# A three-stage decoder-layer kernel: a new order of first-stage takes, a third pair of split tiles in the second stage, and eight product steps issued over each of the two stage changes

## Chip, cores, metric

One Trainium2 chip, all 8 cores. Each core runs the same program on its own 256 of the 2048 tokens, and computes keys, values and recurrent state for the whole sequence by itself: nothing is exchanged between cores while the program runs. The metric is device time in microseconds (us) of the slowest core.

## What is computed

One layer with three causal token mixers on one modulated, normalised input. Cut to what matters:

```python
h = standardize(x) * (1 + scale) + shift            # scale, shift, gate from c @ w_mod
(q_a,k_a,v_a,z_a, q_b,f_b,i_b,z_b, pre_c,post_c,u_c,z_c, g_a,g_b,g_c) = split(h @ w_in)
o_a = stick_breaking(q_a, k_a, v_a)                 # 8 heads x 64, all earlier tokens
o_b = hgrn2(silu(q_b), f_b, i_b)                    # 4 heads x 128, state carried on
o_b = rmsnorm(o_b) * norm_w
y_c = post_c * conv3(pre_c * u_c) * silu(z_c)
merged = sigmoid(g_a)*((o_a*silu(z_a)) @ Wa) + sigmoid(g_b)*((o_b*silu(z_b)) @ Wb) + sigmoid(g_c)*(y_c @ Wc)
out = standardize(alpha * x + (1 + gate) * (merged @ w_out)) * ln_g + ln_b
```

## The kernel before

Everything is float32 in three matmul passes. A weight **unit** (1024 rows by 256 columns) comes from HBM in two pieces of 512 KB into `raw` tiles (`load_piece`, on SP's queue). ScalarE (ACT) rounds each piece into a `hi` tile (`split_high`, L67-70), and VectorE (DVE) or GpSimd (POOL) subtracts that into a `lo` tile (`split_low`, L73-77). A product **step** is three matmuls (`three_passes`, L80-85): hi by hi, hi by lo, lo by hi. There are two pairs of hi and lo tiles, and unit i uses pair i % 2, so its split can start only when unit i-2 is used up.

Each stage (`stage`, in `build`) is a block of five engine programs, written out by hand with semaphores, and ends in a barrier of all engines. On an engine the order is the program's order: what waits there holds up all behind it.

**Stage 1, `prefix`.** Tokens are in five chunks `c` (512, 512, 512, 256, and the core's own 256). ACT and DVE normalise x tiles (`statistics`, `variance`, `roots`, `invert`, `normalise`, in groups 0 to 5), TensorE (PE) transposes them (`turn_x`, L345) inside a product given by `TURN_IN`, ACT modulates (`modulate`, L479-484), and DVE forms the low part (`low_part`, L684-687). PE then works through 104 products: 20 of keys `k` (numbers 0 to 19), 32 of values `v`, and twice 10 of the forget gate `f` and 16 of the input `i`. There are four PSUM banks: product n needs that of n-4 to be taken. ACT takes a product into `ev[n % 2]` (`take`, L513-522), DVE writes the low half there (`take_low`, L696-699), and ACT's queue stores it to HBM one product later (`store`, L532-542). `free_buffer` (L485-503) is what a take waits for: for values and the 256-wide keys a buffer has two places, so a take waits for the store of four products before. But the two kinds lay the places out differently, so at the change from keys to values a take also waits for the store of product n-2. From an `f` product DVE and POOL make decayed keys, PE turns them (`turn_keys`, L354) and ACT copies them (`take_keys`, L551), both two products later; the take that reuses that half buffer waits for the turn. `add_state` (L370) multiplies them with an `i` product.

**Stage 2, `mixers`.** 16 units of 16 steps (`B_UNITS`), each into one of two accumulators; unit i starts only when unit i-2 is taken (`unit_taken`). Between steps PE runs the recurrence: `diagonal` at step 40, then seven `level`s, 14 steps apart (L1007), for which DVE (`operands`, `place_part`, `join`) and POOL (`join`) prepare. At the first step of unit i ACT takes the sigmoid of unit i-1, then splits unit i+1; DVE takes and splits likewise. POOL makes the low part of each unit's second piece up to unit 9, from unit 10 on DVE does. DVE waits for two small parameters (`par_loaded`) ahead of its first step. SP's queue loads `f`, `v`, the parameters, then pieces 4, 5, 6 and on. Mixer outputs are split into `y_bc` as they appear (`high_y`, `low_y`).

**Stage 3, `attention_and_output`.** 64 attention slots, with the merge gates, the branch and the output products woven in. The first `BEFORE = 8` steps of its first unit run ahead of slot 0.

Of the kernel before, what the change touches and what calls it, by code (L numbers as in the profile page):

```python
# [25 lines left out]
P = 128  # L26
# [40 lines left out]
def split_high(nc, w, place, unit, piece):  # L67

    cols = slice(piece * PIECE, (piece + 1) * PIECE)
    return nc.scalar.activation(w["hi"][unit % 2][:, cols], w["raw"][place][:], ACT.Copy)  # L70


def split_low(w, place, unit, piece, engine):  # L73

    cols = slice(piece * PIECE, (piece + 1) * PIECE)
    return engine.tensor_tensor(w["lo"][unit % 2][:, cols], w["raw"][place][:], w["hi"][unit % 2][:, cols].bitcast(F32),  # L76
                                ALU.subtract)
# [62 lines left out]
I_PRE = [n for n in range(NPROD) if PRODUCTS[n][0] == "i" and PRODUCTS[n][3] < NTP]  # L140
DMAS = [{"k": 2, "v": 1, "f": int(c == NC - 1), "i": int(c >= NTP)}[kind] for kind, _, _, c in PRODUCTS]
# [12 lines left out]
def stored_by(n):  # L154

    return 16 * sum(DMAS[m] for m in range(n + 1) if place(m) == place(n))


def prefix(nc, sem, g, w, par, x, w_all, w_mod, scr):
    with ExitStack() as ctx:  # L160
# [33 lines left out]
        acc = [ps(f"acc{i}", [P, 512]) for i in range(NACC)]  # L194
# [40 lines left out]
        def key_cols(n):  # L235
            width = CHUNKS[PRODUCTS[n][3]][1]
            at = width * (place(n) // 2)
            return slice(at, at + width)
# [89 lines left out]
        def _(pe):  # L328
# [89 lines left out]
            for n in range(WB + 2, NPROD):  # L418
# [5 lines left out]
                if keys < len(F_PRE) and F_PRE[keys] <= n - 2:  # L424
                    turn_keys(keys)
                    keys += 1
                if states < len(I_PRE) and I_PRE[states] <= n - 1:
                    add_state(states)
                    states += 1
            add_state(states)  # L430

        @block.scalar
        def _(act):
# [53 lines left out]
            def free_buffer(n):  # L487
# [3 lines left out]
                if pairs and PRODUCTS[n][0] != PRODUCTS[n - 2][0]:  # L491
                    act.wait_ge(stored[place(n - 2)], stored_by(n - 2))
# [11 lines left out]
            def take(n):  # L504
# [6 lines left out]
                if kind == "k":  # L511
                    width = CHUNKS[c][1]
                    ins = nc.scalar.activation(e[:, 0, key_cols(n)].bitcast(F32R), a[:, 0:width], ACT.Copy)  # L513
# [11 lines left out]
            def store(n):  # L525
                kind, u, b, c = PRODUCTS[n]
                e, s = ev[n % 2], stored[place(n)]
                if kind == "k":
                    act.wait_ge(low_taken, n + 1)
                    at, width = CHUNKS[c]  # L530
                    for part in range(2):
                        nc.scalar.dma_start(scr["k"][part, b * P:(b + 1) * P, at:at + width], e[:, part, key_cols(n)]).then_inc(s, 16)  # L532
# [43 lines left out]
            for n in range(NPROD):  # L576
# [6 lines left out]
                if n in MODULATE_AT:  # L583
                    store(n - 1)
                    for k in range(KD):
                        modulate(MODULATE_AT[n], k)
                if n == WB:
                    roots(3)
                    normalise(3)
                if n == N_KEYS + 2:  # L590
                    lower_bound()
# [9 lines left out]
                if keys < len(F_PRE) and F_PRE[keys] <= n - 2:  # L601
# [7 lines left out]
        def _(dve):  # L609
# [80 lines left out]
            def take_low(n):  # L690
# [3 lines left out]
                if kind == "k":  # L694
                    width = CHUNKS[c][1]
                    ins = nc.vector.tensor_tensor(e[:, 1, key_cols(n)], a[:, 0:width], e[:, 0, key_cols(n)], ALU.subtract)  # L696
# [68 lines left out]
            for n in range(NPROD):  # L765
# [15 lines left out]
                if kind in "kv":  # L781
                    if kind == "k" and b < 2 and c == LAST_PRE - 1:
                        statistics(4 + b)
                        variance(4 + b)
                        invert(4 + b)
# [100 lines left out]
LATE_UNITS = 10  # L886
H_TURN, H_STATE, H_OUT, H_MEAN = (H_LEVEL[-1] + n for n in (12, 18, 28, 38))


def mixers(nc, sem, g, w, par, w_all, scr):  # L890

    with ExitStack() as ctx:
# [19 lines left out]
        even_raw = dict(w, raw=[sb(f"raw{i}", [P, PIECE]) for i in range(2)])  # L912
        taps, norm_w = sb("taps", [P, TAPS, WB]), sb("norm_w", [P, 1])
        acc = [ps(f"acc{i}", [P, 2, 512]) for i in range(2)]
# [30 lines left out]
        def raw_of(i):  # L945

            return w if i % 2 else even_raw

        @block.sync
        def _(sp):  # L950
# [6 lines left out]

            sp.dma_start(f[:], scr["f"]).then_inc(hg_loaded, 16)
# [3 lines left out]
            load_piece(4)  # L962
            load_piece(5)
# [1050 lines left out]
```

## Time and profile before

| | us |
|---|---|
| median of 3 runs (803.29 to 805.97) | 804.72 |
| the profiled execution | 802.96 |
| its span, on the slowest core (core 0) | 801.3 |
| spans of the 8 cores | 791.1 to 801.3 |
| core 0: PE busy | 747.6 (93%) |
| core 0: DVE, ACT, POOL busy | 444.6 (55%), 334.5 (42%), 224.3 (28%) |

Some 1.7 us of the execution lie outside the span. Stage 1 of core 0 lasts until about 447, stage 2 from 448.6 to 569, and stage 3 from there. PE is busy nearly throughout, so what can be saved is its idle stretches and the time in which it runs at the lower of its two clock levels. A timeline row gives start, duration, engine, line and operation; in brackets stands how long the engine was idle before it, and what released it.

### The profile page before, as it was taken

The page shows a single profiled execution, that of the slowest core. Times are in us where ns is not written, and L with a number is a line of the kernel's source. Part 1 is how long each engine was busy: PE and PEld are TensorE (multiplying, and loading weights), DVE is VectorE, ACT ScalarE, POOL GpSimd, SP SyncE. Part 2 cuts the span into 40 slices and gives each one's busy share as a digit, 9 for nine tenths or more (in the row PEclk, how much of TensorE's full clock was granted, in tenths as well). Part 3 has the DMA queues.
Part 4 walks back from the last instruction along what each step waited for, and adds up shares of the span by engine and source line. Part 5 has one row for each costly group of instructions (what it writes and reads, how often), then busy time and mean ns, then how long its engine had stood idle before and what let it go on. Part 6 is the DMA issues. An engine that isn't in the chain of part 4 may idle for free. (4 is left out here: it accounts for less than half of the span.)

```text
span 801.3 us, 13563 instructions; the slowest of 8 cores (791.1 to 801.3 us)
## 1 busy us (share of the span) xinstructions
PE 747.6 (93%) x5476; PEld 702.0 (88%) x5476; DVE 444.6 (55%) x636; ACT 334.5 (42%) x549; POOL 224.3 (28%) x231
## 2 busy tenths in 40 slices
PE   3769999899999999999999899998899999999995
PEld 2557779899999889998899899998899999999995
DVE  5787463143234330023400189959687987898587
ACT  5465644222112131121311232444587777777441
POOL 0000021202102120011300355401376767697120
PEclk9999999999999999999999999999999999999998
DMA  8993643664423010010010558494477595683572
GB/s 252 329 310 90 157 124 120 198 212 146 169 80 93 1 60 7 1 66 1 16 51 2 161 158 222 125 246 143 133 182 191 144 231 147 185 214 103 158 198 118
DMA packets 52720, 111.01 MB, mean 139 GB/s; under 512 B 4913, under 2 KB 26417, under 8 KB 51634
## 3 DMA queue, kind: packets, MB, share of 16 engines
q1 hardware_dynamic: 38832, 90.22, 39.4%
q10 hardware_dynamic: 13826, 19.93, 8.1%
q8 instruction: 43, 0.70, 0.4%
q14 instruction: 19, 0.16, 0.1%
HBM read 89.16 MB, written 18.87 MB: 135 GB/s over the span
## 5 line engine op out<-in xcount | busy, mean ns | idle before, releaser
L84 PE MATMUL a_acc<-w_hi,a_hp_hi 128*128 128x256 f32 x448 | 129.6, 289 | 2.7 <-DVE a_ev L699 2.7
L84 PE MATMUL a_acc<-w_lo,a_hp_hi 128*128 128x256 f32 x448 | 127.2, 284 | 0.0
L84 PE MATMUL a_acc<-w_hi,a_hp_lo 128*128 128x256 f32 x448 | 127.2, 284 | 0.0
L76 POOL TENSOR_TENSOR w_lo<-w_raw,w_hi 128x1024 fp32r<-128x1024 f32 x25 | 61.1, 2443 | 170.3 <-ACT w_hi L70 170.3
L84 PE MATMUL a_acc<-a_hp_hi,w_hi 128*128 128x512 f32 (+1 forms) x256 | 99.1, 387 | 6.8 <-DVE a_hp_lo L684 6.5
L84 PE MATMUL a_acc<-a_hp_lo,w_hi 128*128 128x512 f32 (+1 forms) x256 | 95.0, 371 | 0.0
L84 PE MATMUL a_acc<-a_hp_hi,w_lo 128*128 128x512 f32 (+1 forms) x256 | 95.0, 371 | 0.0
L84 PEld LDWEIGHTS a_acc<-w_hi,a_hp_hi 128*128 128x128 f32 x448 | 85.5, 191 | 3.1 <-DVE a_ev L699 3.1
L1911 POOL TENSOR_TENSOR c_hit<-c_hit,c_left 128x512 f32<-128x512 f32 (+1 forms) x64 | 75.3, 1179 | 43.8 <-DVE c_left L1780 42.3
L84 PEld LDWEIGHTS a_acc<-w_lo,a_hp_hi 128*128 128x128 f32 x448 | 85.3, 190 | 0.0
L84 PEld LDWEIGHTS a_acc<-w_hi,a_hp_lo 128*128 128x128 f32 x448 | 85.2, 190 | 0.0
L84 PE MATMUL b_acc<-ho_hi,w_hi 128*128 128x256 f32 (+1 forms) x256 | 75.0, 293 | 4.9 <-DVE w_lo L76 2.9
L70 ACT ACTIVATE w_hi<-w_raw 128x1024 fp32r<-128x1024 f32 x66 | 67.7, 1054 | 27.0 <-PE b_acc L84 13.9
L84 PE MATMUL b_acc<-ho_hi,w_lo 128*128 128x256 f32 (+1 forms) x256 | 73.8, 288 | 0.0
L84 PE MATMUL b_acc<-ho_lo,w_hi 128*128 128x256 f32 (+1 forms) x256 | 73.5, 287 | 0.0
L1780 DVE TENSOR_TENSOR_SCAN c_left<-c_z,c_left,c_hit 128x512 f32<-128x512 f32 x48 | 61.4, 1279 | 20.3 <-ACT c_z L1693 15.4
L76 DVE TENSOR_TENSOR w_lo<-w_raw,w_hi 128x1024 fp32r<-128x1024 f32 x41 | 62.1, 1524 | 17.4 <-ACT w_hi L70 17.0
L84 PEld LDWEIGHTS a_acc<-a_hp_hi,w_hi 128*128 128x128 f32 x256 | 48.9, 191 | 15.4 <-DVE a_hp_lo L684 6.5
L804 DVE COPY state<-a_st 128x128 f32<-128x128 f32 x4 | 1.0, 286 | 103.6 <-PE a_st L370 103.6
L84 PE MATMUL c_acc<-ho_hi,w_hi 128*128 128x256 f32 x192 | 54.4, 283 | 2.4 <-PEq L1957 2.4
L84 PEld LDWEIGHTS a_acc<-a_hp_hi,w_lo 128*128 128x128 f32 x256 | 48.9, 191 | 8.7
L84 PEld LDWEIGHTS a_acc<-a_hp_lo,w_hi 128*128 128x128 f32 x256 | 49.1, 192 | 6.9
(262 smaller groups left out, 1886.8 us busy)
## 6 DMA issues: line engine op xcount, KB each, us to landing
w_raw<-in_w_all SPq DMA_DIRECT2D x66, 512.0 KB, 5.5
a_wm<-in_w_mod SPq DMA_DIRECT2D x16, 512.0 KB, 17.5
values<-a_ev ACTq DMA_DIRECT2D x32, 256.0 KB, 2.3
b_raw<-in_w_all SPq DMA_DIRECT2D x16, 512.0 KB, 4.2
a_arena<-in_x SPq DMA_DIRECT2D x12, 512.0 KB, 8.1
keys<-a_ev ACTq DMA_DIRECT2D x24, 256.0 KB, 3.8
a_arena<-in_w_mod SPq DMA_DIRECT2D x8, 512.0 KB, 5.1
k_hl<-keys SPq DMA_DIRECT2D x8, 512.0 KB, 8.1
```

The costliest lines, as they stand in the source:

```text
L70: return nc.scalar.activation(w["hi"][unit % 2][:, cols], w["raw"][place][:], ACT.Copy)
L76: return engine.tensor_tensor(w["lo"][unit % 2][:, cols], w["raw"][place][:], w["hi"][unit % 2][:, cols].bitcast(F32), ALU.subtract)
L84: mm = nc.tensor.matmul(out, a, b, start=start and n == 0, stop=stop and n == 2)
L804: nc.vector.tensor_copy(state[:, 2 * b + hd, :], st_ps[hd][:, 0:P]).then_inc(state_done, 1)
L1780: nc.vector.tensor_tensor_scan(to[:, 0:width][:, ::-1], miss[:, 0:width][:, ::-1], hit[u % HITS][:, 0:width][:, ::-1], start, ALU.mult, AL ...
L1911: nc.gpsimd.tensor_tensor(hit[u % HITS][:, 0:width], hit[u % HITS][:, 0:width], to[:, 1:width + 1], ALU.mult).then_inc(a_done, 1)
```

## The change

- Stage 1: 256-wide keys lie in `ev` as values do, one place each, and `free_buffer` no longer waits for the store of n-2 at the change of kinds. At product 4 ACT takes and stores before `roots(3)` and `normalise(3)`. The last two groups of tiles are both normalised before product 8 is taken (they stood behind the takes of 8 and 9). The last decayed keys of each pair of heads are turned and copied three products after theirs, not two.
- Stage change 1 to 2: `acc0` is one PSUM tensor of two banks for the whole kernel. PE computes eight steps of the second stage's first unit at the end of the first stage, four on either side of the last `add_state`.
- Stage 2: a third pair of split tiles, in the memory of `y_bc`. Units 4 to 14 are split one unit earlier; unit 2 at step 17 and unit 3 at step 25; unit 16 at step 233 instead of 241. Pieces 4 and 5 are loaded ahead of `f` and `v`. `par_loaded` is awaited in `convolve`. The mixer outputs are split into `y_bc` at steps 242 to 250, in whole tiles.
- Stage change 2 to 3: PE computes the eight steps of the third stage's first unit at the end of the second stage.

```diff
+def keys_due(i):
+    return F_PRE[i] + (3 if i % (2 * LAST_PRE + 2) == 2 * LAST_PRE + 1 else 2)
+AHEAD = 8
+def own_step(nc, out, w, unit, k, cols, g):
+    wk = [w[part][unit % 2][:].rearrange("p (k n) -> p k n", k=KD)[:, k, cols] for part in ("hi", "lo")]
+    own = slice(HALO, HALO + OWN)
+    return three_passes(nc, out, *wk, g["ho_hi"][:, k, own], g["ho_lo"][:, k, own], k == 0, k == KD - 1)
...
+        def key_part(n, part):
+            if CHUNKS[PRODUCTS[n][3]][1] <= 256:
+                return ev[n % 2][:, place(n) // 2, part * 256:(part + 1) * 256]
+            return ev[n % 2][:, part, :]
...
-                if keys < len(F_PRE) and F_PRE[keys] <= n - 2:
+                if keys < len(F_PRE) and keys_due(keys) <= n:
                     turn_keys(keys)
...
+            pe.wait_ge(taken, NPROD - NACC + 1)
+            for place in range(2):
+                pe.wait_ge(w_lo_done[place], len(A_UNITS) + 1)
+            ahead(range(AHEAD // 2))
             add_state(states)
+            ahead(range(AHEAD // 2, AHEAD))
...
-                if pairs and PRODUCTS[n][0] != PRODUCTS[n - 2][0]:
-                    act.wait_ge(stored[place(n - 2)], stored_by(n - 2))
...
+                if kind == "k" and b == 0 and c == LAST_PRE - 1:
+                    for s in (4, 5):
+                        roots(s)
+                        normalise(s)
+                take(n)
+                if n > 2 and n not in MODULATE_AT:
+                    store(n - 1)
                 if n == WB:
                     roots(3)
                     normalise(3)
-                take(n)
-                if n > 2 and n not in MODULATE_AT:
-                    store(n - 1)
-                if kind == "k" and b < 2 and c == LAST_PRE - 1:
-                    roots(4 + b)
-                    normalise(4 + b)
...
+PAIR = [i % 3 for i in range(len(B_UNITS) - 1)] + [1, 0]
+SPLIT_AT = {STEPS * (i - 2) + 1: i for i in range(2, len(B_UNITS) - 1)}
+SPLIT_AT = {n: i for n, i in SPLIT_AT.items() if i > 3}
+SPLIT_AT.update({STEPS + 1: 2, STEPS + 9: 3})
+SPLIT_AT.update({STEPS * (len(B_UNITS) - 2) + 1: len(B_UNITS) - 1, STEPS * (len(B_UNITS) - 2) + 9: len(B_UNITS)})
...
+            load_piece(4)
+            load_piece(5)
             sp.dma_start(f[:], scr["f"]).then_inc(hg_loaded, 16)
             sp.dma_start(v[:], scr["i"]).then_inc(hg_loaded, 16)
...
-            load_piece(4)
-            load_piece(5)
...
-                step(n)
+                if n >= AHEAD:
+                    step(n)
+            pe.wait_ge(unit_taken, len(B_UNITS) - 1)
+            for piece in range(2):
+                pe.wait_ge(w_lo_done[piece], len(B_UNITS))
+            for k_ in range(AHEAD):
+                own_step(nc, acc[0][:, 0, 0:OWN], w, len(B_UNITS), k_, slice(0, P), g)
...
-                    after(act, unit_done, i - 1)
+                    after(act, unit_done, 1 + max([m for m in range(i) if PAIR[m] == PAIR[i]], default=-1))
...
-                if r == 1 and 1 <= i < len(B_UNITS):
-                    split(i + 1)
+                if n in SPLIT_AT:
+                    split(SPLIT_AT[n])
...
+                if n == END_UNIT + 2:
+                    act.wait_ge(unit_done, len(B_UNITS) - 1)
                     act.wait_ge(yb_done, 1)
-                    high_y(0, yb, slice(0, HG))
+                    high_y(0, yb)
                     act.wait_ge(unit_taken, position(U_POST + 1) + 1)
-                    high_y(1, yc, slice(2, WB))
+                    high_y(1, yc)
...
-BEFORE = 8
+BEFORE = AHEAD
...
-                if n == 0:
-                    for s in range(BEFORE):
-                        step(s)
```

DVE's `statistics`, `variance` and `invert` of the last two groups move like ACT's half, and DVE and POOL split by the same `SPLIT_AT`.

## Rows read from the trace of the kernel before

**Rows 1.** The view of the cores, slowest: span, mean granted clock of TensorE.

```profile
core 0: 801.3 us, clock 0.987
```

**Rows 2.** PE's timeline: the first instruction behind each long idle stretch.

```profile
87.89 0.33 PE L345 MATMUL a_tp<-ident,a_arena 128*128 128x128 f32 x1 [1.80 <-DVE a_hp_lo L684]
...
160.55 0.39 PE L84 MATMUL a_acc<-w_hi,a_hp_hi 128*128 128x256 f32 x1 [2.56 <-DVE a_ev L699]
...
293.75 0.33 PE L354 MATMUL a_tp<-ident,a_ev 128*128 128x128 f32 x1 [1.09 <-POOL a_ev L849]
...
302.39 0.58 PE L370 MATMUL a_st<-a_ev,a_arena 128*128 128x128 f32 x1 [2.28 <-ACT a_ev L522]
...
448.59 0.36 PE L84 MATMUL b_acc<-ho_hi,w_hi 128*128 128x256 f32 x1 [1.97 <-PEq L1957]
...
554.43 0.35 PE L84 MATMUL b_acc<-ho_hi,w_hi 128*128 128x256 f32 x1 [2.59 <-DVE w_lo L76]
...
570.00 0.36 PE L84 MATMUL c_acc<-ho_hi,w_hi 128*128 128x256 f32 x1 [2.40 <-PEq L1957]
```

**Rows 3.** ACT's timeline: takes 4 and 5, in stage 1.

```profile
81.08 0.57 ACT L513 ACTIVATE a_ev<-a_acc 128x512 fp32r<-128x512 f32 x1
83.50 0.60 ACT L513 ACTIVATE a_ev<-a_acc 128x512 fp32r<-128x512 f32 x1 [1.84 <-DMA keys<-a_ev]
```

**Rows 4.** ACT's timeline: the takes of the first two value products.

```profile
153.77 0.47 ACT L516 ACTIVATE a_ev<-a_acc,mask 128x256 fp32r<-128x256 f32 x1 [2.43 <-DMA keys<-a_ev]
...
159.51 0.47 ACT L516 ACTIVATE a_ev<-a_acc,mask 128x256 fp32r<-128x256 f32 x1 [5.26 <-DMA keys<-a_ev]
```

**Rows 5.** Window, core 3 then 5: us, busy PE, PEld, DVE, ACT, POOL, clock, DMA, GB/s.

```profile
155.00:170.00 15.00, 15.00 (x129) 15.00 (x128) 5.10 (x10) 2.86 (x6) 0.00 (x0) 1.00 0.70 235
...
155.00:170.00 15.00, 12.13 (x102) 12.14 (x103) 6.21 (x16) 5.04 (x10) 0.00 (x0) 1.00 0.63 199
```

**Rows 6.** Timelines of SP and ACT: a weight load, and takes 63, 64, 65.

```profile
292.78 0.80 SPq L278 DMA_DIRECT2D w_raw<-in_w_all  x2
...
294.51 0.47 ACT L522 ACTIVATE a_ev<-a_acc,mask 128x256 f32<-128x256 f32 x1 [3.63 <-PE a_tp L354]
...
301.87 0.47 ACT L522 ACTIVATE a_ev<-a_acc,mask 128x256 f32<-128x256 f32 x1 [6.36 <-DMA inputs<-a_ev]
...
303.89 0.47 ACT L522 ACTIVATE a_ev<-a_acc,mask 128x256 f32<-128x256 f32 x1 [1.55 <-DMA inputs<-a_ev]
```

**Rows 7.** Windows of core 0 behind its idle stretches; columns as in Rows 5.

```profile
448.59:453.00 4.41, 4.41 (x24) 4.41 (x25) 1.23 (x1) 1.98 (x2) 3.44 (x4) 0.61 0.67 157
...
555.00:556.00 1.00, 1.00 (x6) 1.00 (x6) 1.00 (x2) 0.00 (x0) 0.00 (x0) 0.50 0.70 127
...
570.00:572.90 2.90, 2.90 (x24) 2.90 (x25) 2.11 (x7) 1.98 (x2) 1.52 (x4) 1.00 0.03 6
```

**Rows 8.** Timelines of ACT and DVE in the first units of stage 2.

```profile
458.06 1.06 ACT L70 ACTIVATE w_hi<-b_raw 128x1024 fp32r<-128x1024 f32 x1 [0.21 <-DMA b_raw<-in_w_all]
...
462.49 0.69 DVE L1134 TENSOR_TENSOR b_q<-b_acc,b_sig 128x512 f32<-128x512 f32 x1 [3.38 <-ACT b_sig L1072]
...
464.50 2.85 DVE L1207 TENSOR_TENSOR b_k_left<-b_k,b_suf 128x512 f32<-128x512 f32 x1
```

**Rows 9.** Timelines of DVE and PE at the fifth level.

```profile
496.93 0.68 DVE L1209 TENSOR_TENSOR b_q_right<-b_q,b_f 128x512 f32<-128x512 f32 x1
...
498.39 0.33 PE L1007 MATMUL b_s<-b_q_right,b_k_left 128*128 128x64 f32 x2
```

**Rows 10.** Timelines of DVE and POOL in the last units of stage 2.

```profile
552.53 0.63 DVE L1134 TENSOR_TENSOR b_pre<-b_acc,b_sig 128x512 f32<-128x512 f32 x1
...
557.72 2.39 POOL L1300 TENSOR_TENSOR y_bc<-b_yb,y_bc 128x1024 fp32r<-128x1024 f32 x1 [40.53 <-ACT y_bc L1091]
...
568.33 0.69 DVE L1134 TENSOR_TENSOR za<-b_acc,b_sig 128x512 f32<-128x512 f32 x1 [2.47 <-ACT b_sig L1072]
```

More of the change, by code:

```diff
@@ L193, in prefix @@
         lbt = sb("lbt", [P, 4, HG])
-        acc = [ps(f"acc{i}", [P, 512]) for i in range(NACC)]
+        acc = [g["acc0"][:, 512 * i:512 * i + 512] for i in range(2)] + [ps(f"acc{i}", [P, 512])[:] for i in range(2, NACC)]
         tp = [ps(f"tp{i}", [P, 512]) for i in range(2)]
@@ L600, in _ @@
                         split(j)
-                if keys < len(F_PRE) and F_PRE[keys] <= n - 2:
+                if keys < len(F_PRE) and keys_due(keys) <= n:
                     take_keys(keys)
@@ L781, in _ @@
                 if kind in "kv":
[L782 to L785, printed above, removed]
+                    if kind == "k" and b == 0 and c == LAST_PRE - 1:
+                        for s in (4, 5):
+                            statistics(s)
+                            variance(s)
+                            invert(s)
                     take_low(n)
@@ L910, in mixers @@
         ones, eps, tables = sb("ones", [P, P]), sb("eps", [P, 1]), sb("tables", [P, 1])
-        even_raw = dict(w, raw=[sb(f"raw{i}", [P, PIECE]) for i in range(2)])
+        third = {part: g["y_bc"][:, 2 * n:2 * n + 2].rearrange("p a b t -> p (a b t)") for n, part in enumerate(("hi", "lo"))}
+        three = {part: [t[:] for t in w[part]] + [third[part]] for part in ("hi", "lo")}
+        odd_raw = dict(three, raw=w["raw"])
+        even_raw = dict(three, raw=[sb(f"raw{i}", [P, PIECE]) for i in range(2)])
         taps, norm_w = sb("taps", [P, TAPS, WB]), sb("norm_w", [P, 1])
-        acc = [ps(f"acc{i}", [P, 2, 512]) for i in range(2)]
+        acc = [g["acc0"][:].rearrange("p (b t) -> p b t", b=2), ps("acc1", [P, 2, 512])]
         s_ps = ps("s", [P, 2, 512])
@@ L1088, in move_queries, with high_y @@
                                                 ).then_inc(q_moved, 16)
-            def high_y(n, tile, cols):
-                nc.scalar.activation(y_bc[:, 2 * n, cols, :], tile[:, cols, :], ACT.Copy).then_inc(y_hi_done, 1)
+            def high_y(n, tile):
+                nc.scalar.activation(y_bc[:, 2 * n], tile[:], ACT.Copy).then_inc(y_hi_done, 1)
             split(1)
@@ L1318, in _ @@
                 nc.gpsimd.memset(k_left[i][:], 0.0).then_inc(set_up, 1)
+            split(2)
             pool.wait_ge(hg_loaded, 32)
             nc.gpsimd.tensor_scalar(k[:], f[:], -1.0, 1.0, ALU.mult, ALU.add).then_inc(prepared, 1)
-            split(2)
-            for n in range(B_STEPS + STEPS):
-                i, r = divmod(n, STEPS)
-                if r == 1 and 1 < i < LATE_UNITS - 1:
-                    split(i + 1)
+            for n in range(B_STEPS):
+                if n in SPLIT_AT and 2 < SPLIT_AT[n] < LATE_UNITS:
+                    split(SPLIT_AT[n])
                 if n == H_DIAG + 2:
@@ L1443, in attention_and_output @@
         o_ps, y_ps = ps("o", [P, OWN]), ps("y", [P, OWN])
-        acc = [ps(f"acc{i}", [P, 2, OWN]) for i in range(2)]
+        acc = [g["acc0"][:, 512 * i:512 * i + 512].rearrange("p (b t) -> p b t", b=2) for i in range(2)]
         ident, gate1, y_bc, ho_hi, ho_lo = (g[n] for n in ("ident", "gate1", "y_bc", "ho_hi", "ho_lo"))
```

76 lines of the change are left out of this document (33 added, 43 removed).

## The prediction

> **What bounds the kernel now.** The page's first part comes first: TensorE (PE) is busy for 93% of the span of the slowest core [rows 1], no other engine for more than 55%. So I read PE's timeline for the instructions behind its idle stretches, and for each stretch the timeline of the engine that ended it. Behind the start-up, which the change leaves alone, the idle stretches that it touches are those of [rows 2]: 1.80 us ahead of a turn of x, 2.56 in the first values, 1.09 ahead of turned keys, 2.28 ahead of an `add_state`, 1.97 and 2.40 at the stage changes, and 2.59 late in stage 2. The second thing is the granted clock. Behind the idle at 554.43 the granted clock stood at 0.50, that is at 1.2 GHz of the two levels of 1.2 and 2.4. The 24 matmuls of the first eight steps of a stage took 4.41 us behind the first stage change, at a mean of 0.61, and 2.90 behind the second, at 1.00 throughout [rows 7]: 0.12 each at the full level, and a fall of the clock costs 4.41 - 2.90 = 1.5 us. The idle ahead of them was 1.97 us where the clock fell and 2.40 where it stood [rows 2], so idle of 2 us does not settle whether it falls.
>
> The sum is made for core 0 of the profiled execution, 802.96 us, which is 1.8 under the median; a gain in it is carried over to the median.
>
> **Stage 1, take 4 ahead of normalising.** Take 5 waited for the store of product 3, which stands behind take 4, and take 4 stood behind `normalise(3)` [rows 3]. Now that store leaves some 5 us earlier, and take 5 runs when ACT is through, at 81.08 + 0.57 = 81.65 instead of 83.50: 1.85 earlier, and with it store 5 and the modulation for which PE idled 1.80. Normalising both last groups ahead of take 8 makes takes 8 and 9 later, and store 7, low part 9 and the next modulation stand behind them; what was hidden by three products on PE may show. Bounds of the whole: 0 and 1.85. I take **1.6**, near the row, with a little given back.
>
> **Stage 1, first values.** Take 20 waited 2.43 us for the store of product 18, and take 21 5.26 us for that of 19, issued only behind take 20 [rows 4]. PE idled 2.56 for it, as product 25 needs take 21. Without the waits take 22 is the first that needs store 18 (there at 153.77), and take 23 needs store 19, there by 159.5 at the latest; PE wants take 23 for product 27, two products of 2.9 us behind 25, at about 163.7. So nothing new is late: **2.56**, lower bound 0. This is not on every core: core 3 was busy for all 15 us of that window, core 5 for 12.13 [rows 5].
>
> **Stage 1, keys turned a product later.** The turn at 293.75 no longer stops PE: +1.09, per pair of heads. But take 63 waits for this turn, the store of product 62 follows take 63, take 64 waits for its landing, and the first `add_state` for take 64. Take 64 came 7.36 us after take 63, beside a weight load issued at 292.78; take 65 came 2.02 us after take 64, with no load beside it [rows 6]. Now the turn comes at 293.75 - 1.09 + 2.9 = 295.6 and take 63 at 296.3; PE reaches `add_state` at about 300.1 - 1.1 = 299.0 and must find take 64 half a us before. So a landing of over 2.2 us stops PE. Between the two rows the wait is 0 to 5.2 us. I take it that the landing is tied to the end of the load, so that `add_state` starts at 302.39 as before: 0 in the first pair. In the second, where `add_state` did not wait before, I take half of the 1.09: **0.5** in all. Best case 1.09 + 2.28 + 1.09 = 4.4; worst case a landing that takes 7.36 from the later issue in both pairs, -1.8 - 4.1 = -5.9.
> The Trainium skill (DMA: Bandwidth & Descriptors, Queues, rings and completion order) says that each DMA engine alternates between the queues by packets, and that a completion count lands only after every earlier write of that engine, across its queues. By that rule the landing stays with the load's, which is what I took; without it the store would land after 2.02 us and the term would be 4.4, a rival below.
>
> **Stage change 1 to 2.** PE ended at 448.59 - 1.97 = 446.6 and started step 8 at 453.0, 4.41 us into the stage [rows 7]. Now it issues the eight steps (2.9 us) in stage 1, its short waits for the last takes fall under four of them (some 0.3 us, an estimate; bounds 0 and the whole barrier's 1.0), and it ends at about 446.6 + 2.9 - 0.3 = 449.2. The barrier then costs PE between 1.0 us (568.33 + 0.69 to 570.00 at the other change [rows 2, 10]) and 1.97: step 8 at 450.2 to 451.2, and I take 450.4, **+2.6**. If the clock falls behind the shorter idle too, 1.5 less.
>
> **Head of stage 2, what is moved past what.** Pieces 4 and 5 land ahead of `f` and `v` now, and awaiting the parameters in `convolve` keeps DVE's first take from waiting for them at the end of that queue: nothing, as long as that edit is there. But ACT now splits unit 3 at step 25, ahead of the sigmoid of unit 1 (step 33), and that split waits for pieces 6 and 7. Piece 5, the fourth transfer of 512 KB, landed at 458.06, 9.5 us into the stage [rows 8]; the fifth and sixth should land near 10.4 and 11.5. Then split 1.06, sigmoid 0.6, DVE's take 0.69: unit 1 is taken at 13.9. PE, eight steps ahead and at full clock, has `diagonal` at 2.9 + 5.7 + 0.3 + 2.9 = 11.8 and waits for that take: 2.1 us, bounds 0 and 3; with pieces landing a little faster in the new order 1.6. PE comes closer to DVE as well: DVE's first `k_left` (464.50, 15.9 us into the stage) moves by about 1 us only, `diagonal` by over 2, and at the fifth level DVE was ready at 496.93 + 0.68, 0.78 ahead of PE [rows 8, 9]. That gives 0.5 of waiting. Together **-2.1**.
>
> **Third pair.** At 554.43 unit 14 waited for its split behind DVE's backlog. Now it is split a unit earlier, but the unit also needs unit 12 taken, in DVE's order at 552.53 + 0.63 = 553.2 [rows 10]. So the idle does not go, it shrinks: +1.3. The clock fell there [rows 7]; it fell behind 2.59 and 1.97 us and stood behind 2.40 [rows 2, 7]; 2.59 - 1.3 leaves 1.3, less than any of these, and I take it to stand: +1.5. **2.8**, bounds 0 and 4.1. The whole-tile splits into `y_bc` (POOL's 2.39 [rows 10], the like on ACT and DVE) run under unit 15 and the eight steps behind it; without that cover they would cost up to 4 us.
> The same row pair bears on the engines' ports: `k_left`, with two inputs in SBUF, took 2.85 us with a POOL split beside it, and `q_right`, the same size, 0.68 alone [rows 8, 9]. The Trainium skill (SBUF — State Buffer, Who interferes with whom) calls the pair of ports that VectorE and GpSimd share an exclusive lock, with the loser blocked for a whole instruction. Splits keep their place in a unit, so I count the same number of blocked operations; the last rival counts more.
>
> **Stage change 2 to 3.** PE ended at 570.00 - 2.40 = 567.6 and started step 8 at 572.9 [rows 2, 7], 5.3 us on. Now 2.9 and a barrier between 1.0 and 1.97, say 1.3, make 4.2, less what slot 0 found ready under the eight steps (ACT's split, POOL's mask): 0 to 2.9, I take 0.7. **+0.4**.
>
> **Sum.** 1.6 + 2.56 + 0.5 + 2.6 - 2.1 + 2.8 + 0.4 = 8.4 us: 794.6 for the profiled execution and **796.3** for the median.
>
> **Rivals.** (1) *The new waits take more*: keys in both pairs land 7.36 us after the later issue (0.5 becomes -5.9 at worst, and about -2.5 if half of that), the head waits its 3 us (-0.9) and its wait ends in a fall of the clock (-1.5): 8.4 - 3.0 - 2.4 = 3.0, so 801.7. For it: the row of 7.36. Against it: that row is of one pair in one core. (2) *The waits do not come*: stores land in 2.02 us (4.4 for 0.5) and pieces 6 and 7 in time (0 for -2.1): 8.4 + 3.9 + 2.1 = 14.4, so 790.3. Against it: the rows of both places show loaded queues [rows 6, 8]. (3) *Not what it says*: the eight steps only wait earlier for the stage's last takes and splits, both changes give nothing, and the slowest core is one like core 3, without the idle in the values; the clock falls at unit 14 as before: 8.4 - 2.6 - 0.4 - 2.56 - 1.5 = 1.3, so 803.4. (4) *Slower, by the port lock in stage 2*: each further `k_left` or `join` of DVE caught beside a POOL operation costs 2.85 - 0.68 = 2.17 us of a chain that led PE by 0.78 [rows 8, 9]. Five caught use up the 8.4 (10.85 - 0.78 = 10.1); with six, 12.2 come off it, and it is 3.8 us slower: 808.5. The skill's rule in the paragraph on the third pair is the mechanism. Against it: one split per unit, as before.
>
> **Chances.** My sum 0.55, (1) 0.17, (2) 0.16, (3) 0.06, (4) 0.06. A measurement of this kernel tells about 0.3%, 2.4 us, from no change: faster by more 0.87, within it 0.07, slower 0.06. The range leaves out a good half of (2) below and (3), (4) and part of (1) above: 790.5 to 801.5.
>
> **What would show it.** In PE's timeline of after: no idle at the turn of chunk 2 nor in the values; none at `turn_keys`, but a wait for ACT's `a_ev` at the first `add_state` of each pair; 24 `acc0` matmuls ahead of each stage change and an idle of 1.0 to 1.5 us behind them, clock 1.00 behind both; a wait at `diagonal` for the take of unit 1, with ACT's `w_hi` released by a DMA before it; at unit 14 an idle near 1.3 to 1.8 us released by DVE's take, not by `w_lo`. The forecast is wrong if the clock falls behind the changes all the same, if the landings at the keys are far from the load's end, or if more `k_left` or `join` take over 2 us than in the kernel before.

## The result and the profile after

The changed kernel takes 802.66 us in the median of 21 runs, the kernel before 806.61 in 21 runs beside them (804.72 in the three known ahead of the prediction). The ratio is 0.9949, with a 95% interval of 0.993 to 0.9968: **4.1 us faster** (2.6 to 5.6), where 8.4 were forecast. The median lies above the range of 790.5 to 801.5; 804.72 x 0.9949 = 800.6 would lie in its upper end. The sign was right and the size twice what came.

The view of the cores, and the page's first part for the slowest:

```profile
core 0: 796.0 us, clock 0.990
core 1: 788.5 us, clock 0.989
...
core 3: 798.9 us, clock 0.985
```

```profile
PE 748.4 (94%) x5476; PEld 702.4 (88%) x5476; DVE 443.0 (55%) x636; ACT 334.0 (42%) x548; POOL 223.5 (28%) x230
```

Core 0, for which the sum was made, went from 801.3 to 796.0 (5.3 less); the slowest core is now core 3. So a gain on one core does not carry over whole to a maximum over eight. In some executions, whatever the kernel, two or more cores run most of stage 1 at a lower granted clock and take some 13 to 15 us longer; the ratios leave out executions that this made clearly longer, and the first stretch of e7 and e13 is read without such cores. PE's timeline of core 0 of the changed kernel, at the places of [rows 2]:

```profile
116.19 0.44 PE L364 MATMUL a_tp<-ident,a_arena 128*128 128x128 f32 x2 [2.91 <-DVE state L715]
...
300.03 0.71 PE L389 MATMUL a_st<-a_ev,a_arena 128*128 128x128 f32 x4 [1.59 <-ACT a_ev L549]
...
445.64 0.36 PE L85 MATMUL acc<-ho_hi,w_hi 128*128 128x256 f32 x1 [1.21 <-PEq L1989]
...
460.55 0.68 PE L1037 MATMUL b_s<-b_q,b_k 128*128 128x128 f32 x4 [2.82 <-DVE b_q L1178]
...
547.98 0.38 PE L85 MATMUL acc<-ho_hi,y_bc 128*128 128x256 f32 x1 [0.39 <-DVE b_pre L1178]
...
563.45 0.41 PE L1621 MATMUL c_z<-k_hl,q_hl 128*128 128x384 f32 x1 [0.95 <-PEq L1989]
564.35 0.33 PE L1626 MATMUL c_z<-c_later,c_ident_r 128*128 128x128 f32 x1 [0.48 <-POOL c_later L1931]
...
580.89 0.39 PE L1647 MATMUL c_o<-c_aT_hi,v_hl 128*128 128x256 f32 x1 [2.00 <-DVE c_aT_lo L1819]
```

The 1.80, 2.56 and 1.09 of [rows 2] are gone, the idle stretches at both changes are down from 1.97 and 2.40 to 1.21 and 0.95, and the one at unit 14 from 2.59 to 0.39. Four are new or longer: the next turn of x (2.91; it was 1.37), the diagonal (2.82), POOL's mask (0.48), and the first weighted values of stage 3 (2.00).

One core is not enough to weigh this, so I cut every core's PE timeline at the same instructions in all kernels (the start of the first product, of the first turned keys, of the last but one `add_state`, of the last `level`, of the first scores `c_z`, and the end of PE's work) and took the mean of the eight cores. The last but one `add_state` is used as the last one has four more steps ahead of it in the changed kernel. (The last two of the 28 calls, which followed each other at once before, are counted as one here, so the last but one starts at 441.85 on core 0 before and at 437.20 in the changed kernel.)

| us, mean of 8 cores | before | changed | changed again (e15) | forecast for the changed |
|---|---|---|---|---|
| first product to turned keys | 232.1 | 229.8 | 230.3 | -4.2 |
| turned keys to last but one `add_state` | 182.4 | 181.8 | 182.1 | -0.5 |
| from there to the last `level` | 70.7 | 72.8 | 74.0 | -0.5 |
| last `level` to first scores | 60.9 | 56.2 | 56.1 | -3.2 |
| first scores to end | 220.6 | 222.9 | 222.1 | 0 |

The differences sum to -3.2 for the first profile and to -2.1 for e15. The gain in the second half of stage 2 is larger than forecast; the head of stage 2 and stage 3 lose what was to be nothing.

The **head of stage 2** on core 3, PE's timeline, windows on the diagonal in the changed kernel and (second fence) in the kernel before, and ACT's timeline:

```profile
454.52 0.39 PE L85 MATMUL acc<-ho_hi,y_bc 128*128 128x256 f32 x1 [0.82 <-POOL y_bc L78]
...
459.92 0.57 PE L1037 MATMUL b_s<-b_q,b_k 128*128 128x128 f32 x3 [3.70 <-DVE b_q L1178]
...
459.92:463.43 3.51, 3.51 (x22) 3.51 (x23) 3.48 (x2) 1.06 (x1) 3.37 (x2) 0.70 0.70 237
```

```profile
452.71:454.50 1.79, 1.79 (x19) 1.79 (x18) 1.79 (x2) 0.00 (x0) 1.79 (x1) 1.00 0.54 206
```

```profile
449.37 1.06 ACT L71 ACTIVATE y_bc<-b_raw 128x1024 fp32r<-128x1024 f32 x1 [2.54 <-DMA b_raw<-in_w_all]
450.94 1.06 ACT L71 ACTIVATE y_bc<-b_raw 128x1024 fp32r<-128x1024 f32 x1 [0.52 <-DMA b_raw<-in_w_all]
456.16 1.06 ACT L71 ACTIVATE w_hi<-w_raw 128x1024 fp32r<-128x1024 f32 x1 [4.15 <-DMA w_raw<-in_w_all]
457.43 1.06 ACT L71 ACTIVATE w_hi<-w_raw 128x1024 fp32r<-128x1024 f32 x1 [0.21 <-DMA w_raw<-in_w_all]
458.39 0.58 ACT L1118 ACTIVATE b_sig<-b_acc 128x512 f32<-128x512 f32 x1
```

ACT stands 4.15 us at the landing of piece 6, then splits unit 3, and only then takes the sigmoid of unit 1, for which the diagonal waits. That is the queue that the prediction named, on all eight cores, with 2.25 to 3.70 us of idle; three cores also wait 0.6 to 0.9 for unit 2's low part. Behind the wait the clock fell on seven of eight cores (0.70 as the mean of 3.5 us on core 3, where it was 1.00 before), so the diagonal and what follows took 1.7 us more (8.5 instead of 6.8 to the first level, on most of them).

**Stage 3** on core 3: ACT's and SP's timelines behind the second change.

```profile
567.28 2.58 SPq L1570 DMA_DIRECT2D w_raw<-in_w_all  x2
...
573.86 1.06 ACT L71 ACTIVATE w_hi<-w_raw 128x1024 fp32r<-128x1024 f32 x1
577.28 1.06 ACT L71 ACTIVATE w_hi<-w_raw 128x1024 fp32r<-128x1024 f32 x1 [0.88 <-DMA w_raw<-in_w_all]
```

The load of this unit is issued 567.28 - 564.96 = 2.3 us behind the first scores, and ACT comes to its split at 8.9 us. On core 0 of the kernel before (SP's and ACT's timelines) it was issued 2.3 us into the stage and split 11.0 us in, as the eight steps lay ahead of the scores:

```profile
572.32 2.58 SPq L1535 DMA_DIRECT2D w_raw<-in_w_all  x2
...
580.99 1.05 ACT L70 ACTIVATE w_hi<-w_raw 128x1024 fp32r<-128x1024 f32 x1
```

Two us of grace for the landing are gone.

### The profile page after: what moved, and what is told of

It reads as the page before. It is cut to its first block and busy times, and to the rows that moved or that the text cites. A ratio compares the mean times of both kernels' runs of the same rounds, so it can differ in the third digit from the quotient of the medians.

```text
span 798.9 us, 13562 instructions; the slowest of 8 cores (788.5 to 798.9 us)
## 1 busy us (share of the span) xinstructions
PE 748.4 (94%) x5476; PEld 702.4 (88%) x5476; DVE 443.0 (55%) x636; ACT 334.0 (42%) x548; POOL 223.5 (28%) x230
## 5 line engine op out<-in xcount | busy, mean ns | idle before, releaser
L85 PE MATMUL acc<-ho_hi,w_hi 128*128 128x256 f32 (+1 forms) x304 | 86.8, 286 | 1.2 <-PEq L1989 1.2
L85 PE MATMUL acc<-ho_hi,w_lo 128*128 128x256 f32 (+1 forms) x304 | 86.2, 284 | 0.0
L85 PE MATMUL acc<-ho_lo,w_hi 128*128 128x256 f32 (+1 forms) x304 | 86.0, 283 | 0.0
L78 DVE TENSOR_TENSOR w_lo<-w_raw,w_hi 128x1024 fp32r<-128x1024 f32 x38 | 56.2, 1487 | 27.2 <-ACT w_hi L71 26.9
L85 PE MATMUL acc<-w_hi,a_hp_hi 128*128 128x256 f32 x240 | 68.9, 287 | 0.0
L85 PE MATMUL acc<-w_hi,a_hp_lo 128*128 128x256 f32 x240 | 67.8, 283 | 0.0
L85 PE MATMUL acc<-w_lo,a_hp_hi 128*128 128x256 f32 x240 | 67.8, 283 | 0.0
L85 PE MATMUL a_acc<-w_hi,a_hp_hi 128*128 128x256 f32 x208 | 59.9, 288 | 0.0
L85 PEld LDWEIGHTS acc<-ho_lo,w_hi 128*128 128x128 f32 x304 | 58.0, 191 | 1.8
L85 PE MATMUL a_acc<-w_lo,a_hp_hi 128*128 128x256 f32 x208 | 58.8, 283 | 0.0
L85 PE MATMUL a_acc<-w_hi,a_hp_lo 128*128 128x256 f32 x208 | 58.8, 283 | 0.0
```

The costliest lines, as they stand in the source:

```text
L78: return engine.tensor_tensor(w["lo"][pair][:, cols], w["raw"][place][:], w["hi"][pair][:, cols].bitcast(F32), ALU.subtract)
L85: mm = nc.tensor.matmul(out, a, b, start=start and n == 0, stop=stop and n == 2)
```

## The experiments

All are edits of the changed kernel. Where a time is given, its ratio is to the kernel before on the same chip.

**e1: the sigmoid of unit 1 ahead of the split of unit 3.**

```diff
-SPLIT_AT.update({STEPS + 1: 2, STEPS + 9: 3})
+SPLIT_AT.update({STEPS + 1: 2, 2 * STEPS + 1: 3, 2 * STEPS + 13: 4})
```

> The changed kernel, but unit 3 is split at step 33, behind the sigmoid and the take of unit 1 (not at step 25, ahead of them), and unit 4 at step 45 (not 33). Theory: the wait at the diagonal (2.25 to 3.70 us on all cores of the changed kernel) is ScalarE standing at the landing of piece 6 with the sigmoid of unit 1 behind it, and the low clock behind that wait (diagonal of 3.46 us where it took 1.75) comes from it. Then the wait goes on all cores, the clock stands, diagonal to first level is 6.8 us again on all cores, and the kernel is some 4.3 us faster than the changed one (0.6 to 2.7 from the wait and 1.6 from the clock), about 1.1% below the kernel before. Rival: the diagonal also waits for keys (POOL) or parameters of its own, or the DVE backlog only moves to the first levels: then 0 to 1 us.

Measured 0.9964 (0.9928 to 1.0), not the 1.1% that the theory wanted, and by the clock not to be told from the changed kernel. The wait at the diagonal is gone on seven cores (0.47 on one), no clock fell behind it, and the first level comes 6.8 us behind the diagonal on those seven: the cause of the wait is shown. But of the 4.1 us saved up to the first level (32.0 to 27.9) 2.3 are lost again in the levels, 43.1 us instead of 40.8. DVE's and POOL's timelines and PE's second level, core 0:

```profile
455.34 0.68 DVE L1252 TENSOR_TENSOR b_k_left<-b_k,b_suf 128x512 f32<-128x512 f32 x1
455.95 2.89 DVE L1254 TENSOR_TENSOR b_q_right<-b_q,b_f 128x512 f32<-128x512 f32 x1
...
460.28 2.83 DVE L1263 TENSOR_TENSOR b_f<-b_f 128x512 f32<-128x512 f32 x1 [0.30 <-POOL b_suf L1348]
463.04 1.21 DVE L78 TENSOR_TENSOR w_lo<-b_raw,w_hi 128x1024 fp32r<-128x1024 f32 x1
464.77 3.09 DVE L78 TENSOR_TENSOR y_bc<-w_raw,y_bc 128x1024 fp32r<-128x1024 f32 x1
467.78 0.68 DVE L1252 TENSOR_TENSOR b_k_left<-b_k,b_suf 128x512 f32<-128x512 f32 x1
```

```profile
455.52 2.77 POOL L78 TENSOR_TENSOR w_lo<-w_raw,w_hi 128x1024 fp32r<-128x1024 f32 x1 [2.44 <-ACT w_hi L71]
...
460.20 2.36 POOL L78 TENSOR_TENSOR w_lo<-b_raw,w_hi 128x1024 fp32r<-128x1024 f32 x1
464.37 2.40 POOL L78 TENSOR_TENSOR y_bc<-w_raw,y_bc 128x1024 fp32r<-128x1024 f32 x1 [1.81 <-ACT y_bc L71]
```

```profile
469.16 0.41 PE L1046 MATMUL b_s<-b_q_right,b_k_left 128*128 128x64 f32 x2 [1.24 <-DVE b_k_left L1252]
```

Three splits lie on DVE within 14 us (454.20 to 467.86), and POOL's three fall on DVE's operations: 2.89, 2.83 and 3.09 us where 0.68, 0.69 and 1.21 are seen alone. The second `k_left` starts 12.4 us behind the first. So in the first levels PE waits for DVE's chain (1.24 us ahead of the second): the price of rival (4), at another place than I had it.

**e2: the eight steps over the first change undone** (no `ahead` in stage 1, `step(n)` for all n in stage 2).

> The changed kernel with the first eight steps of stage 2 issued in stage 2 again, as before; all else as changed. Theory: PE reaches the diagonal 2.9 us later and finds unit 1 taken, so that nothing of the eight steps' gain of 2.7 us is missed: last add_state to diagonal takes 19.4 us as in the kernel before (20.2 in the changed one), and the clock falls behind the stage change and not behind the diagonal. The whole is 0 to 1.5 us faster than the changed kernel. Rival: the eight steps are worth their 2.7 us and the diagonal's wait is there without them too: 3 to 4 us slower.

Measured 0.9894 (0.9857 to 0.993). From the `add_state` at which I had read 19.4 and 20.2 (445.18 and 440.53 on core 0) to the diagonal it is 19.3 us, as expected. What the theory left out is that the first level then comes 6.9 us behind the diagonal and not 8.4. From the last but one `add_state` to the last level it is 70.4 us, where the changed kernel takes 72.8 (73.7 as the mean of the seven profiles here that leave its head alone), and the kernel before 70.7. With the steps PE gets from the last `add_state` to step 8 in 5.1 us (440.53 to 445.64 on core 0) for 7.8 (445.18 to 453.0), so 2.7 are saved at the change and 5 to 6 are lost behind it; without them the diagonal waits 0.5 on the mean. With the third pair caught up early, as here, the steps over this change make the kernel slower by 2.4 to 3.3 us. No run has the late catch-up of e5 without these steps, so what they are worth there is not shown.

**e3: the eight steps over the second change undone** (they stand ahead of slot 0 in stage 3 again).

> The changed kernel with the eight steps of the third stage issued in the third stage again. Theory: stage 3 goes back from 222.8 us (mean over cores, from the first scores to the end) to 220.5, as ScalarE's split of the third weight unit comes 2 us later after its loads were issued and no longer waits for them, and the wait for POOL's mask (0.49) is gone; the change itself costs 1.2 us more. In sum 0.8 us faster than the changed kernel, within 0.3%. Rival: the waits for weights in stage 3 (1 to 2 us at about 580 and 655 on three cores) are chance of the loads and stay; then it is 1 us slower.

Measured 0.9987 (0.996 to 1.0015). Stage 3 takes 220.4 us on every core but one (220.7), and no wait for weights is left on any core; ACT's timeline of core 4 has both splits without a wait, the first 8.7 us behind the load's issue at 566.86, as in the kernel before (580.99 - 572.32); on core 3 of the changed kernel it is 6.6:

```profile
575.54 1.05 ACT L71 ACTIVATE w_hi<-w_raw 128x1024 fp32r<-128x1024 f32 x1
577.96 1.06 ACT L71 ACTIVATE w_hi<-w_raw 128x1024 fp32r<-128x1024 f32 x1
```

Last level to first scores is 58.1 (56.2 with the steps). So 1.9 us are paid back for 1.7 to 2.5: over this change the steps are worth nothing, and the waits some 17 and 93 us behind the first scores (2.00 and 2.29 us at most) are theirs, not chance. The time is no better than the changed kernel's, as its head was 1.2 us worse in this profile (74.0); for so small a sum the intervals decide nothing.

**e4: units 4 to 14 split one unit later**, as before the change (`STEPS * (i - 1) + 1`).

> The changed kernel with units 4 to 14 split where they were split before, one unit later, and the third pair still in use. Theory: the idle at unit 14 is 2.6 us again (1.1 in the changed kernel, as a mean), released by the low part and not by the take of unit 12, and the clock falls behind it on most cores: 3.2 us slower than the changed kernel. Rival: the third pair gives its gain by being another buffer, not by the earlier split: no difference.

Measured 0.9985 (0.9926 to 1.0044). PE's timeline at unit 14, core 0:

```profile
551.02 0.36 PE L85 MATMUL acc<-ho_hi,y_bc 128*128 128x256 f32 x1 [2.60 <-DVE y_bc L78]
```

The low part releases it again, with 2.20 us as the mean (1.10 in the changed kernel, 2.42 before) and a fall of the clock on three cores (one, seven). Last level to first scores is 57.7, 1.5 us more than with the earlier split and not 3.2: so 1.5 us of the gain is the earlier split's, half of what I gave it here.

**e5 and e6: the third pair caught up only behind the levels**; e6 also splits stage 3's third unit four steps later (`+ LATER * (i == 1)`, LATER = 4, on three engines).

```diff
-SPLIT_AT = {n: i for n, i in SPLIT_AT.items() if i > 3}
-SPLIT_AT.update({STEPS + 1: 2, STEPS + 9: 3})
+SPLIT_AT = {n: i for n, i in SPLIT_AT.items() if i > 13}
+SPLIT_AT.update({STEPS * (i - 1) + 1: i for i in range(2, 12)})
+SPLIT_AT.update({STEPS * 10 + 9: 12, STEPS * 11 + 1: 13})
```

> The changed kernel, but units 3 to 10 are split at the first step of the unit ahead, as before the change (3 at step 33, 4 at 49, ... 10 at 145), and the third pair is caught up only behind the levels (11 at 161, 12 at 169, 13 at 177, 14 at 193 as changed). Theory: the changed kernel, and run e1 with two splits between steps 33 and 49, lose in the levels what the stage change gave, because VectorE's chain (subtraction of a split, k_left, q_right, place, join, take) has one split more in it and GpSimd's splits fall on its operations (2.8 us where 0.7). Without the extra split, last but one add_state to last level takes 68.4 us (20.3 + 6.8 + 41.3), where it is 72.8 in the changed kernel and 71.0 in e1: 4.4 us faster than the changed kernel, ratio to before about 0.989. Rival: VectorE's chain is bound by itself whatever the order, from a first k_left at about 13 us of the stage on: 70.5 us, 2.3 faster than the changed kernel.

> e5, and in stage 3 the split of the third weight unit comes four steps later on ScalarE, VectorE and GpSimd. Theory: behind the second stage change ScalarE reached this split 2 us earlier than before, ahead of the landing of its pieces, and exponentials stood behind it (idle of 2.00, 0.99 and 0.46 us at 15.4 us behind the first scores on three cores, and more at 90). Then stage 3 takes 221.2 us on every core (222.9 as the mean of the changed kernel), 1.6 us faster than e5. Rival: only the place at 15.4 goes and the one at 90 stays: 0.5 us.

e5: 0.9894 (0.984 to 0.9947); 69.4 us from the last but one `add_state` to the last level (41.3 of them in the levels, 21.1 and 7.1 ahead), 67.9 on the best core, between my 68.4 and the rival's 70.5. Four cores wait 0.8 to 1.4 us for unit 2's low parts. e6: 0.9894 (0.9824 to 0.9964), 69.8. Its stage 3 has a wait of 0.35 us at 15.2 on every core in place of up to 2.0 on some, and takes 221.4: 0.3 us better than e5's 221.7, so nearer to the rival.

**e7: the old order of takes in stage 1; e12: take 4 ahead, but the last two groups normalised behind takes 8 and 9.**

> The changed kernel with the takes of stage 1 in the old order against the normalising: take 4 behind normalise(3), the last two groups normalised behind takes 8 and 9, on ScalarE and VectorE. Theory: the new order gives back what it gains. The idle at 84 to 88 us is 1.1 us again on nearly every core and the idle of 1.2 to 3.5 us at 110 to 115 becomes shorter and rarer (mean 0.8 us); from first product to first turned keys about 230 us as in the changed kernel (229.8 as the mean of 40 cores). Rival (my forecast): 1.6 us longer, 231.4.

> The changed kernel, with take 4 ahead of normalise(3) as changed, but the last two groups of tiles normalised behind takes 8 and 9 as before. Theory: take 4 ahead removes the idle at 84 to 88 (1.14 us in the kernel before, 0.84 in e7) and the early normalising of both groups is what brought the new idle at 78 to 92 and lengthened that at 108 to 118 us: here 78 to 92 is under 0.4 us as the mean of the cores and 108 to 118 is 0.5 to 0.8. Rival: take 4 ahead only moves the wait, as normalise(3) is behind it: 78 to 92 stays at 0.8 to 1.3.

PE's idle at 78 to 92 us and at 108 to 118, means of the cores: 1.1 and 0.8 in the kernel before, 0.8 and 0.5 in e7, 0.5 and 1.2 in the changed kernel, 1.4 and 1.6 in e15. From first product to turned keys e7 took 229.4 us (mean of six cores), the changed kernel 229.8: the new order gives nothing that these profiles show. e12 gave 0.0 and 0.6 and a stretch of 226.8 us, 3 us under the changed kernel, which looked like the cause; e14, with the same order, had 0.5 and 1.5 and 229.5 us, and e13 228.7 (mean of four cores). So e12's gain did not come again, and that the early normalising ate the gain of take 4 is not shown. What did eat it stands in the next section.

**e8: the wait for the store of two products before put back, and all keys turned two products later.**

> The changed kernel with the wait for the store of the product two before at the change from keys to values, and with all decayed keys turned two products after theirs. Theory (my forecast): idle of 1.9 us as the mean of the cores at 151 to 160 us, as in the kernel before, and 1.09 us ahead of each of the two late turns, with add_state behind the first waiting less than the 1.6 us of the changed kernel: first turned keys to last but one add_state 182.4 us (181.8 in the changed kernel). Rival: the new places of the 256-wide keys gave the gain in the values and the wait costs nothing: 0 at 151 to 160.

PE's timeline of core 3, and ACT's:

```profile
166.06 0.58 PE L85 MATMUL acc<-w_hi,a_hp_hi 128*128 128x256 f32 x1 [4.24 <-DVE a_ev L729]
```

```profile
157.59 0.47 ACT L545 ACTIVATE a_ev<-acc,mask 128x256 fp32r<-128x256 f32 x1 [2.27 <-DMA keys<-a_ev]
...
165.01 0.47 ACT L545 ACTIVATE a_ev<-acc,mask 128x256 fp32r<-128x256 f32 x1 [6.95 <-DMA keys<-a_ev]
```

Idle in the values is 3.1 us as the mean of the cores (1.9 before), on seven of eight; in the fifteen profiles without that wait it is 0.00 on every core. The 1.08 ahead of both late turns is back on all cores, and turned keys to `add_state` takes 182.7. Both terms are the edits'.

**e9 and e10: two sums.** e9 is e6 with e7's order, e10 is e2 with e7's order and the later split of e6.

> Run e6 with the old order of takes in stage 1 (as in e7): the changed kernel with all eight steps over both changes, the third pair caught up behind the levels, the split of stage 3 four steps later. Theory, from the segments: first product to turned keys 229.2 us, last but one add_state to last level 69.5, last level to first scores 57, stage 3 221.4. That is 3.5 us under the changed kernel, ratio to before 0.989 to 0.991. Rival: the old order of takes costs its 1.6 us again: 0.992.

> Run e2 (the eight steps of stage 2 back in stage 2, third pair as changed) with the old order of takes in stage 1 and the split of stage 3 four steps later. Theory: last but one add_state to last level 70.4 us as in e2, last level to first scores 56.2, stage 3 221.4: the same sum as e9 within 0.5 us, ratio 0.989 to 0.991, so that the eight steps over the first change are worth nothing even where nothing else is lost by them. Rival: they are worth their 2.7 us once the head is in order: e9 is 2 to 3 us faster than e10.

0.9943 (0.9855 to 1.0032) and 0.9995 (0.9903 to 1.0087): neither reached the 0.989 to 0.991 expected, and the intervals are too wide to say more. e9's first stretch took 234.4 us where 229.2 was expected, with 2.8 us of idle at 78 to 92 and 2.6 at 105 to 125. The heads are as expected: 69.0 and 70.4 us.

**e11: f, v and the parameters ahead of pieces 4 and 5.**

> The changed kernel with f, v and the parameters loaded ahead of pieces 4 and 5, as before the change. Theory: the wait at the diagonal is ScalarE's for the landing of piece 6, whatever stands ahead of it in the queue, so all six pieces and the two tensors still land at the same time: the wait stays at 2.7 us; but the wait for the low part of unit 2 (0.3 to 0.9 us on three cores) grows by about 1 us and comes on every core, as pieces 4 and 5 land some 2.5 us later. Rival: the order of the queue is what makes the head late, and the wait at the diagonal goes.

PE's timeline, core 3:

```profile
458.90 0.35 PE L85 MATMUL acc<-ho_hi,y_bc 128*128 128x256 f32 x1 [2.59 <-DVE y_bc L78]
461.29 0.39 PE L85 MATMUL acc<-ho_hi,y_bc 128*128 128x256 f32 x1 [0.72 <-POOL y_bc L78]
463.28 1.94 PE L1037 MATMUL b_s<-b_q,b_k 128*128 128x128 f32 x15 [0.30 <-POOL b_k L1359]
```

The wait moved to unit 2's low part (1.6 to 3.2 us on every core) and left 0.3 or less at the diagonal; the stretch takes 73.2 us. What I expected of the place was wrong, as the wait at the diagonal is used up on the way, but the queue's order is worth nothing either way (72.8 and 74.0 us in the two profiles of the changed kernel).

**e13, e14 and e15: the better versions beside the changed kernel, on one chip.** e13 is e12 and e2, e14 is e12 and e5, e15 the changed kernel again.

> Run e12 (take 4 ahead of normalise(3), the last two groups normalised behind takes 8 and 9) with the eight steps of stage 2 back in stage 2 (e2). Theory: 226.8 us from first product to turned keys as in e12 (229.8 in the changed kernel), 70.4 us from last but one add_state to last level as in e2 (72.8 in the changed kernel): 5.4 us faster than e15, the changed kernel on the same chip, and the best of all runs. Rival: the 226.8 of e12 is chance of one profile; then 2.4 us faster than e15.

> Run e12 with the third pair caught up only behind the levels (e5), all eight steps over both changes. Theory: 226.8 us in stage 1 and 69.4 from last but one add_state to last level, 57.4 and 221.7 behind it: 5 us faster than e15, within 0.5 us of e13, so that the eight steps over the first change give nothing that their absence does not. Rival: 2 to 3 us faster than e13.

> The changed kernel once more, beside e13 and e14 on the same chip. Every theory: 0.5% under the kernel before (0.993 to 0.997), first product to turned keys 229 to 231 us as the mean of the cores, wait at the diagonal of 2.2 us or more on every core, its first matmuls at the low clock on most.

| | ratio to before | 95% interval | last but one `add_state` to last level |
|---|---|---|---|
| e13 | 0.9913 | 0.9875 to 0.9952 | 70.5 |
| e14 | 0.9876 | 0.9806 to 0.9946 | 69.8 |
| e15, changed | 0.992 | 0.987 to 0.9969 | 74.0 |

e13 was to be 5.4 us faster than e15, or 2.4 by its rival; by the clock it is 0.6 faster, with intervals that overlap, and 3.5 in the stretch of the table. e15 came as expected, a little under its 0.993. e14 is the best found: some 10 us under the kernel before (0.0124 x 804.72) and about 3.5 under the changed one (0.992 - 0.9876), for the 5 expected; the head alone gives 74.0 - 69.8 = 4.2. Its interval overlaps e15's, so that it beats the changed kernel is likely by the segments and not proved by the clock.

## Why the forecast was twice too large

By the steps of the prediction:

- **First values, 2.56: right.** All idle there is gone (e8 brings it back). The mean of the cores is 1.9 us, and core 3, the slowest of the changed kernel, had none of it to lose [rows 5].
- **Keys, 0.5: right.** Idle at the turns is 0 and the first `add_state` waits 1.4 to 1.9 for ACT's `a_ev`, as foreseen; over the stretch 0.3 to 0.7 us are gained as the mean of the cores. Take 64 now comes 3.8 us behind the store that it waits for (295.72 to 299.50 on core 0), between the two rows of 7.36 and 2.02. Core 0 was not typical: before, only cores 0 and 7 waited at an `add_state`, and now all do.
- **Take 4, 1.6: failed.** The step that failed is "that store leaves some 5 us earlier". ACT's timelines of core 0, before and (second fence) changed, with takes 2 and 3 as the common start, as the changed kernel reached them 2.2 us later on this core:

```profile
70.27 1.08 ACT L513 ACTIVATE a_ev<-a_acc 128x512 fp32r<-128x512 f32 x2
...
78.89 0.81 ACTq L532 DMA_DIRECT2D keys<-a_ev  x2
```

```profile
72.50 1.08 ACT L540 ACTIVATE a_ev<-a_acc 128x512 fp32r<-128x512 f32 x2
...
78.25 0.60 ACT L540 ACTIVATE a_ev<-acc 128x512 fp32r<-128x512 f32 x1 [4.67 <-PE acc L85]
78.28 0.81 ACTq L559 DMA_DIRECT2D keys<-a_ev  x2
...
83.31 0.57 ACT L540 ACTIVATE a_ev<-acc 128x512 fp32r<-128x512 f32 x1
```

  In the kernel before the issue of that store (78.89) stands 2.2 us ahead of take 4's own row (81.08, [rows 3]), which I had not looked for. Counted from take 2, as the mean of the cores, take 4 comes 4.4 us earlier (6.4 us for 10.8) but the store only 2.1 (6.5 for 8.6). Take 4 has waits of its own: for product 4 on core 0, and on the other seven for the landing of the store before it. And the landing takes longer: take 5 came 3.6 to 4.6 us behind the issue before, and comes 4.9 to 6.2 behind it on the three cores where it still waits. So take 5 is 2.4 us earlier on core 0, which the sum was made for, but 1.0 in the mean and 0.2 later in e15; and PE waits more at the next turn of x. The stretch shows no gain from it.
- **Change 1 to 2, +2.6: right by itself.** The idle is 1.21 and the clock stands behind it on all cores.
- **Head of stage 2, -2.1: mis-sized.** The queue was right (ACT's split waits for piece 6 with the sigmoid behind it), and unit 1 was taken 14.1 to 16.7 us into the stage for my 13.9. But the wait at the diagonal is 2.25 to 3.70, three cores have another 0.6 to 0.9, and the fall of the clock behind it, which I had only in rival (1), costs about 1.7 us on seven of eight cores. Change and head together, forecast at +0.5, measured 70.7 - 72.8 = -2.1, and -3.3 in e15.
- **Third pair, 2.8, and change 2 to 3, +0.4: too small.** Last level to first scores is 4.7 us shorter, for 3.2. At unit 14 the idle went from 2.42 to 1.10 as the mean and the falls of the clock from seven cores to one; at the change the idle went from 2.40 to 0.95, and three falls to one.
- **Stage 3, nothing but what slot 0 found ready: failed.** It is 1.5 to 2.3 us longer: 0.48 for the mask, up to 2.00 at the first weighted values and up to 2.29 some 90 us in, on some cores with a fall of the clock. e3 shows that the eight steps are the cause. This is the rule that I had applied at one head and left out at the other: whatever PE gains at a stage's start is taken from the time in which the first loads land.

With what was measured in place of the failed steps, 8.4 - 1.6 (take 4) - 2.6 (0.5 to -2.1 at the head) - 1.9 (stage 3) + 1.5 (4.7 for 3.2) = 3.8, against the 4.1 by the ratio. That it comes so close is partly luck: what the third pair gave beyond its term covers losses that I did not foresee. The case came near my rival (1), for its second reason (the head's wait ends in a fall of the clock) and not its first (the keys). In e1 an operation of DVE with two inputs in SBUF took 2.89 us beside a POOL split and 0.68 without one, and it ended 0.55 us behind that split (458.84 and 458.29), as if it had started only then. The Trainium skill (SBUF — State Buffer, Who interferes with whom) calls the pair of ports that the two engines share an exclusive lock, held for a whole instruction; the trace agrees. In e1 this is a part of what keeps PE waiting for DVE in the first levels, and the splits on DVE itself are the other.

What stays open: why stage 1's first stretch differs by up to 11 us between cores of one profile, with the same instructions (most of it is PE's idle: in sum 8.8 us on core 5 of the changed kernel and 16.0 on core 7, with 224.7 and 235.9 us); why the store's landing takes longer at its new place; and which idle leads to a fall of the clock.

## What to carry to other kernels

Work of the bounding engine that is pulled over a stage boundary gains only if the loads and the other engines' chains behind the boundary are early by as much: list who must be ready at the new time (here ACT's split behind piece 6, DVE's chain of levels, ACT's split in stage 3) before counting it. When a buffer is added so that work can be done earlier, catch up where the helper engines have room, not beside their tightest chain: e5 did the same catching up over 100 steps later, and its head took 3.4 to 4.6 us less than that of the changed kernel. And before a take is moved to let its store go earlier, look for the row of the store's issue, not of the take.

## What the runs showed of the hardware

The clock does not follow the length of one idle stretch. In the changed kernel it fell on seven of eight cores behind the wait of 2.25 to 3.70 at the diagonal, but not on core 0 with 2.82; on none behind 1.21 at the first change, and on one core behind 0.95 and 0.48 at the second.

The time from a store's issue to the take that waits for its landing is 3.6 to 6.2 us for the same two transfers of 256 KB (product 3's): 3.6 to 4.6 on the eight cores of the kernel before, with 4.6 on core 0 (78.89 to 83.50), and 4.9 to 6.2 on three cores of the changed kernel. Core 6 has 6.0, in ACT's timeline. For one smaller store in [rows 6] it was 2.02.

```profile
77.92 0.81 ACTq L559 DMA_DIRECT2D keys<-a_ev  x2
...
83.96 0.60 ACT L540 ACTIVATE a_ev<-acc 128x512 fp32r<-128x512 f32 x1 [2.15 <-DMA keys<-a_ev]
```
